# Three-product fp32 matmuls on one core: the bf16 product of each contraction block placed next to its two fp32r products

**Profile.** One profiled execution on the slowest core, in us unless ns is written; L12 is line 12 of the kernel. 1 busy time (PEld: TensorE's weight loads), 2 busy tenths in 40 slices (PEclk: granted clock), 3 DMA queues, 4 the chain that ended last, 5 costly groups with the idle time before them and its releaser, 6 DMA issues. The chain is left out here.

```text
span 1693.5 us, 30551 instructions
## 1 busy us (share of the span) xinstructions
PE 1492.2 (88%) x11512; PEld 1336.8 (79%) x11512; DVE 1131.0 (67%) x1743; ACT 891.5 (53%) x1699; POOL 289.7 (17%) x333
## 2 busy tenths in 40 slices
PE   6996999988878999989766679898898889789999
PEld 4876899977757999979666567777877778589998
DVE  4794677775665777747999955657566665357775
ACT  4343544555555555548766565454465464355443
POOL 3000311130002111127555400002100003031111
PEclk9998999989987999979899989999999989999999
DMA  7230455544712555524323322223434424145552
GB/s 282 100 125 25 156 194 190 183 149 117 191 67 100 181 193 192 181 86 166 121 100 103 122 99 100 100 100 125 162 125 146 140 101 149 50 150 181 193 190 83
DMA packets 35306, 233.58 MB, mean 138 GB/s; under 512 B 3840, under 2 KB 6912, under 8 KB 7936
## 3 DMA queue, kind: packets, MB, share of 16 engines
q1 hardware_dynamic: 30816, 223.75, 36.8%
q10 hardware_dynamic: 3216, 4.19, 1.5%
q0 software_dynamic: 1168, 4.20, 0.9%
HBM read 227.93 MB, written 4.19 MB: 137 GB/s over the span
## 5 line engine op out<-in xcount | busy, mean ns | idle before, releaser
L1420 DVE TENSOR_TENSOR w_lo<-raw,w_hi 128x1024 bf16<-128x1024 f32 x420 | 538.4, 1282 | 212.4 <-ACT w_hi L898 210.4
L898 ACT CAST w_hi<-raw 128x1024 fp32r<-128x1024 f32 x420 | 438.5, 1046 | 340.0 <-PE ps L367 165.1
L361 PE MATMUL ps<-xa_hi,w_hi 128*128 128x256 f32 x1680 | 450.6, 304 | 50.1 <-DVE xa_lo L1435 27.7
L362 PE MATMUL ps<-xa_lo,w_hi 128*128 128x256 f32 x1680 | 425.2, 289 | 0.0
L361 PEld LDWEIGHTS ps<-xa_hi,w_hi 128*128 128x128 f32 x1680 | 332.1, 198 | 63.6 <-DVE xa_lo L1435 34.5
L362 PEld LDWEIGHTS ps<-xa_lo,w_hi 128*128 128x128 f32 x1680 | 333.1, 198 | 0.7
L367 PE MATMUL ps<-xa_bf,w_lo 128*128 128x256 bf16 x1680 | 233.2, 285 | 45.1 <-DVE w_lo L1420 45.0
L367 PEld LDWEIGHTS ps<-xa_bf,w_lo 128*128 128x128 bf16 x1680 | 153.1, 102 | 78.5 <-DVE w_lo L1420 51.0
L361 PE MATMUL ps<-xb_hi,w_hi 128*128 128x256 f32 x704 | 192.4, 308 | 19.1 <-DVE xb_lo L1433 11.0
L362 PE MATMUL ps<-xb_lo,w_hi 128*128 128x256 f32 x704 | 179.5, 290 | 0.0
L361 PEld LDWEIGHTS ps<-xb_hi,w_hi 128*128 128x128 f32 x704 | 139.1, 198 | 30.9 <-issue 18.4
(11 more groups left out here) (276 smaller groups left out, 2378.2 us busy)
## 6 DMA issues: line engine op xcount, KB each, us to landing
raw<-weights SPq DMA_DIRECT2D x210, 1024.0 KB, 4.8
band<-arena ACTq DMA_DIRECT2D x1, 3072.0 KB, 34.0
arena<-band POOLq DMA_DIRECT2D x8, 256.0 KB, 3.3
arena<-gla_masks SPq DMA_DIRECT2D x1, 1088.0 KB, 15.2
H<-x_t SPq DMA_DIRECT2D x1, 1024.0 KB, 4.9
arena<-mem_t POOLq DMA_DIRECT2D x1, 1024.0 KB, 5.9
arena<-band POOLq DMA_DIRECT2D x8, 128.0 KB, 2.6
out_t<-H ACTq DMA_DIRECT2D x8, 128.0 KB, 2.0
```

The costliest lines, as they stand in the source:

```text
L361: mm(ps[:, bank, 0:T], w_hi[:, s, k], X.hi[:, k], start=k == 0, stop=False)
L362: mm(ps[:, bank, 0:T], w_hi[:, s, k], X.lo[:, k], start=False, stop=False)
L898: nc.scalar.copy(w_hi[:, j % HI_SLOTS].rearrange("p k n -> p (k n)"), raw[:, j // 2 % RING, j % 2]).then_inc(hi_done, 1)
L1420: TT(w_lo[:, j % HI_SLOTS].rearrange("p k n -> p (k n)"), raw[:, j // 2 % RING, j % 2], w_hi[:, j % HI_SLOTS].rearrange("p k n -> p (k n)" ...
```

**Old kernel.**

| | before |
|---|---|
| runs, us | 1695.38, 1696.86, 1696.87 |
| profiled execution, us | 1695.38 |
| its span, us | 1693.5 |
| PE busy, us (share) | 1492.2 (88%) |
| PEld busy, us (share) | 1336.8 (79%) |
| DVE busy, us (share) | 1131.0 (67%) |
| ACT busy, us (share) | 891.5 (53%) |
| POOL busy, us (share) | 289.7 (17%) |
| matmuls on PE | 11512 |
| mean granted TensorE clock | 0.939 of full |

**Reference program.**

```python
def first_block(x, ...):                 # DEPTH = 2
    h = x
    for layer in range(DEPTH):
        if layer < N_A:
            h = h + gla_mixer(rms_norm(h, a_norm[i]), ...)            # gated linear attention
        else:
            k_sh, v_sh = shared_kv(h, kv_norm, w_kv, k_norm)
            h = h + diff_mixer(rms_norm(h, b_norm[j]), k_sh, v_sh, ...)  # differential attention
        h = h + sqrelu_mlp(rms_norm(h, mlp_norm[layer]), mlp_w1[layer], mlp_w2[layer])
    return h

def second_block(x, mem, ...):           # DEPTH_2 = 1
    u = rms_norm_2(h, norm_mix[i])
    proj = u @ w_in[i]
    y_a = conformer_conv_branch(...) @ w_conv_out[i]
    y_b = ssd_branch(...) @ w_ssd_out[i]
    y_c = swa_branch(...) @ w_attn_out[i]
    h = h + (gates[..., 0, :] * y_a + gates[..., 1, :] * y_b + gates[..., 2, :] * y_c) @ w_mix_out[i]
    h = h + memory_cross_attention(rms_norm_2(h, norm_xattn[i]), rms_norm_2(mem, norm_mem[i]), ...)
    u = rms_norm_2(h, norm_mlp[i])
    return h + jnp.square(jax.nn.relu(u @ w_mlp_up[i])) @ w_mlp_down[i]

def reference(x, ...):
    return second_block(first_block(x, ...), mem_2, ...)
```

**Change tried.** In `chunk`, the eight bf16 matmuls, which stood in a second loop behind the sixteen fp32r matmuls, move into the first loop, so that the order is hi, lo, bf for each `k`. The wait for `w_lo` (`lo_done`) moves from between the two loops to the front of the chunk, and in a chunk that starts on new activations the wait for `bf` stands beside that for `lo`. In `half_chunk` both halves get the same order; before, the first half ran its eight fp32r matmuls and then four bf16, and the second half four bf16 and then eight fp32r. The bf16 matmuls that add the causal mask are treated likewise: in `diff_scores` each follows its own fp32 matmul, and in `quad` one matmul of 512 columns becomes four of 128, each behind the fp32 matmul that it adds to. The number of matmuls in the chunks, their operands and their shapes stay as they were.

```diff
@@ chunk
                 pe.wait_ge(hi_done, c + 1)
+                pe.wait_ge(lo_done, c + 1)
                 if not isinstance(c, int) or c >= banks:
                     pe.wait_ge(bank_free, c - banks + 1)
                 for k in range(KC):
                     if build is not None:
+                        pe.wait_ge(X.bf_done, KC * build + k + 1)
                         pe.wait_ge(X.lo_done, KC * build + k + 1)
                     mm(ps[:, bank, 0:T], w_hi[:, s, k], X.hi[:, k], start=k == 0, stop=False)
                     mm(ps[:, bank, 0:T], w_hi[:, s, k], X.lo[:, k], start=False, stop=False)
-                pe.wait_ge(lo_done, c + 1)
-                for k in range(KC):
-                    if build is not None:
-                        pe.wait_ge(X.bf_done, KC * build + k + 1)
                     last = mm(ps[:, bank, 0:T], w_lo[:, s, k], X.bf[:, k], start=False, stop=k == KC - 1)
                 last.then_inc(gemm_done, 1)
@@ half_chunk
                 pe.wait_ge(hi_done, c + 1)
+                pe.wait_ge(lo_done, c + 1)
                 pe.wait_ge(bank_free, c - BANKS + 1)
                 for n in range(2):
                     to = ps[:, bank, n * T:(n + 1) * T]
-                    if n == 0:
-                        for k in range(4):
-                            x, w = 4 * half + k, 4 * n + k
+                    for k in range(4):
+                        x, w = 4 * half + k, 4 * n + k
+                        if n == 0:
+                            pe.wait_ge(XB.bf_done, KC * build + x + 1)
                             pe.wait_ge(XB.lo_done, KC * build + x + 1)
-                            mm(to, w_hi[:, s, w], XB.hi[:, x], start=k == 0, stop=False)
-                            mm(to, w_hi[:, s, w], XB.lo[:, x], start=False, stop=False)
-                        pe.wait_ge(lo_done, c + 1)
-                        for k in range(4):
-                            x, w = 4 * half + k, 4 * n + k
-                            pe.wait_ge(XB.bf_done, KC * build + x + 1)
-                            mm(to, w_lo[:, s, w], XB.bf[:, x], start=False, stop=k == 3)
-                    else:
-                        for k in range(4):
-                            x, w = 4 * half + k, 4 * n + k
-                            mm(to, w_lo[:, s, w], XB.bf[:, x], start=k == 0, stop=False)
-                        for k in range(4):
-                            x, w = 4 * half + k, 4 * n + k
-                            mm(to, w_hi[:, s, w], XB.hi[:, x], start=False, stop=False)
-                            last = mm(to, w_hi[:, s, w], XB.lo[:, x], start=False, stop=k == 3)
+                        mm(to, w_hi[:, s, w], XB.hi[:, x], start=k == 0, stop=False)
+                        mm(to, w_hi[:, s, w], XB.lo[:, x], start=False, stop=False)
+                        last = mm(to, w_lo[:, s, w], XB.bf[:, x], start=False, stop=k == 3)
                 last.then_inc(gemm_done, 1)
@@ diff_scores
                     mm(s[:, c, 0:(t + 1) * P], d_q[rows, h, t * P:(t + 1) * P], d_k[rows, h, 0:(t + 1) * P],
                        start=True, stop=False)
-                for c in range(2):
                     last = mm(s[:, c, t * P:(t + 1) * P], ident_b[:], later_b[:], start=False, stop=True)
@@ quad
                         mm(ps[:, 5, i * P:(i + 1) * P], da_m[:, ...].to_broadcast([P, P]), upto_m,
-                           start=i == 0, stop=False)
-                    last = mm(ps[:, 5, :].rearrange("p (h l) -> p h l", h=4), later_b[:], ident_b[:].unsqueeze(1).to_broadcast([P, 4, P]),
-                              start=False, stop=True)
+                           start=True, stop=False)
+                        last = mm(ps[:, 5, i * P:(i + 1) * P], later_b[:], ident_b[:], start=False, stop=True)
                     last.then_inc(sa["c"], 1)
```

**After the run.** The kernel now needs 1.1% more time.

The changed kernel takes 1713.25 us in the median against 1696.86 us before, 16.4 us more; the ratio is 1.011 with a 95% interval of 1.0089 to 1.0131. It is slower, as forecast, but by a third of the 48 us that were forecast.

A forecast was written before the change was run, and what follows sets the result against it. The prediction took TensorE itself to bound a chunk, and summed 1697 + 55 (switches) - 10 (hidden) + 13 (w_lo wait) - 10 (earlier ends) = 1745 us, between 1692 and 1830, with chance 0.80 of slower.

The forecast's parts named there:

- the price of a switch: In the weight chunks: about 0.02 us per fp32r/bf16 pair; seven more pairs cost 0.14 us a chunk, times 394 chunks 55 us.
- the length of 0.36 us of the first fp32r matmul: In a weight chunk: looks dearer, but its start is recorded some 0.025 us after the last bf16 start, so mostly hidden.
- The step that hid too little: Chunks that fill waits of the attention and SSD stages were to hide perhaps 10 us of the 55 us of switches.
- The late wait for w_lo: At the front of each chunk: the wait holds back the whole chunk, at most 53 us, taken as 13 us.
- The earlier end on new activations: Chunks waiting for new activations end about seven bf16 steps sooner: 14 x 0.75, some 10 us saved.

**Why the prediction had the direction right and the size wrong.**

**The main cause of the measured 16.4 us is two costs of about the same size.** The first is that in `diff_scores` two score matmuls of 64 rows each no longer run side by side: with that reordering alone the kernel took 1707.2 us, a ratio of 1.0058 (1.0041 to 1.0075), about 10 us. The second is that the eight bf16 products of each chunk alternate with the fp32r ones: with that and the earlier wait for `w_lo` alone it took 1706.16 us, 1.0048 (1.0032 to 1.0065), about 8 us net of what the same order gives back in chunks on new activations. The new mask matmuls of `quad` alone made 0.9997 (0.9984 to 1.0011). The three differences from 1 add up to 0.0103, against 0.011 for the whole change.

**The step that was missing: the pair of score matmuls.** The prediction did not price `diff_scores` at all; its sum has terms for the weight chunks alone. A unit of `diff_scores` is the scores of one head for 128 of the tokens, against 128 or 256 keys: two fp32 matmuls of 64 rows each, every one of them two instructions, and two masks. The first 0.2 us of a unit of 256 keys, before (line 576) and after (line 564), show what ran in it:

```profile
446.94 0.49 PE L576 MATMUL ps<-arena 64*128 64x256 f32 x2
```

```profile
457.41 0.48 PE L564 MATMUL ps<-arena 64*128 64x256 f32 x1
```

Before, two instructions start within 0.007 us of each other, and two more 0.32 us later; after, the two of one half are 0.32 us apart and nothing runs beside them. So before, the halves ran side by side. In the trace before, the scores of both 64-row halves, four instructions, hold PE for 0.64 us until the masks start (256 keys); in the trace after, each half takes 0.63 us by itself, because a mask matmul over all 128 rows stands between them. The masks are a little dearer apart as well: 0.09 of the 0.72 us that such a unit grows by. A unit grows from 0.55 to 1.06 us (128 keys) or from 0.76 to 1.48 us (256 keys); at these lengths eight of each make 8 x 0.51 + 8 x 0.72 = 9.8 us. That it is the pairing and not the type is shown by two kernels whose masks are fp32 and add 1 in place of a large negative number, so that the block holds no bf16 instruction: in the old order 1704.01 us, in the new 1716.39 us. A cost of changing between 64 and 128 rows is not where most of the time went either: the mask starts 0.31 us after the last score instruction in both orders, and only the change back, from mask to score, shows one, 0.16 us where the second mask followed the first after 0.07. The Trainium skill, TensorEngine Tiling (Array Packing), Tiling Modes, Key Properties, says that different tiles of the array can load weights and multiply in parallel; the trace agrees for two 64-row tiles that are neighbours in program order (0.64 us for two, 0.63 us for one).

Nearly all of the lengthening was paid, although PE was idle for 16 of the 102 us of that stage. With the reordering of `diff_scores` alone, the sixteen blocks from first score to last mask grew by 11.6 us in the trace (the last four, at a granted clock of 0.50 in both kernels, by more than the others), the stage by 10.2 us, and PE's idle time in it fell only from 16.0 to 13.1 us. Up to some 2 us of the 10.2 may be the clock's: the granted clock of the stage fell from 0.87 to 0.84, as it did, with 2.4 us more, in a kernel that had the new order in the chunks on new activations alone. The waits behind the masks fit this. Who waited for the mask matmuls, in the kernel before:

```profile
  DVE arena L1633: 6.3, 9
```

and after:

```profile
  DVE arena L1619: 15.2, 12
```

This is VectorE's maximum over the scores, the next link of a chain (scores, maximum, exponential, difference, transpose, product): its wait for the masks grew from 6.3 to 15.2 us. The kernel has one place for the scores, and those of a unit wait until the exponentials of the unit before have read it. Idle time of PE on such a chain is waiting and not room.

**The step that was mis-sized: the price of a switch.** The prediction read about 0.02 us for a pair of switches, fp32r to bf16 and back, at the one pair that a chunk held, and multiplied by 7 more pairs and 394 chunks: 55 us. The period of a chunk in the MLPs went from 2.793 to 2.853 us (full) and from 2.780 to 2.853 us (half): 0.009 to 0.010 us for each added pair, and 298 x 0.060 + 96 x 0.073 = 24.9 us if every chunk paid it. The reading itself holds, though it hung on the third decimal: (0.82 - 0.27) / 5 as printed is 0.110 us, which would have left 0.01 us and not 0.02. The starts in the trace give 0.109 us a bf16 step and 0.019 us for the pair. Nor was the bf16 step, taken from another chunk, another one in the MLP chunk, as the last six of its eight bf16 matmuls show:

```profile
1613.74 0.82 PE L367 MATMUL ps<-xa_bf,w_lo 128*128 128x256 bf16 x6
```

What failed is carrying the price over from a run of eight bf16 matmuls to single ones. In the chunks before, the starts of the first and the second bf16 matmul are 0.122 us apart and the later ones 0.109 us, so 0.012 us of the 0.019 us of the old pair lie at a step that a single bf16 matmul between fp32r ones does not have. In the new order the three steps of a block take 0.357 us, where two fp32r steps of 0.119 us and a bf16 step of 0.109 us would take 0.347 us: 0.010 us a pair, and eight of these stand in place of one of 0.019 us. Whether the change of type itself or the order of the weight loads makes this price, no run separates. What the prediction did see rightly is that the length of 0.36 us of the first fp32r matmul is mostly no cost.

**The step that hid too little.** The prediction took 10 us of the 55 for hidden. With the products alone in the new order the kernel took some 8 us more, where the switches would make 24.9 us if nothing were hidden or given back. The three MLPs account for about that: 12.8 us of switches, less 4.6 us that the first chunk of each gave back (its last matmul starts 0.46 to 0.72 instead of 2.16 us after the last activation), are 8.2 us, and together they grew by 1.45 + 2.81 + 3.66 = 7.9 us. So most of the other 12 us, outside the MLPs, was hidden or given back. In the 191 us of the SSD projections this is seen in place: before, VectorE was busy for 180 us and PE for 138; with the products alone in the new order PE became 8 us busier and the stage no longer. For the stages ahead of them one profiled execution does not settle it.

**The late wait for w_lo.** The prediction added 13 us for waiting at the front of the chunk. In the changed kernel the waits put down to it fell from 45.0 to 14.4 us, with 25.5 us there that have no releaser, and all idle time ahead of the matmuls of `chunk` fell from 114.3 to 103.1 us. No sign of the 13 us is left; the wait by itself was not run.

**The earlier end on new activations** was forecast at 10 us, 14 chunks by 0.75 us. The sign was right: the new order in the sixteen such chunks alone took 1691.16 us, 0.9967 (0.9957 to 0.9977), 5.6 us less. In the first chunk of an MLP the gain was larger than forecast, the last matmul starting 0.72 instead of 2.16 us after the last activation, since the granted clock there, where PE had just waited 3 us for its operands, was 0.50, that is 1.2 GHz: a step is 0.21 us and not 0.11. For a cold array the Trainium skill, TensorE: Matmul & The Clock Gate, section "Wait — 56ns, not 53.3ns?", has one start per N / 1.2 GHz, an estimate of 0.213 us for 256 columns; the trace agrees, with eight steps in 1.72 us. In the profiled execution part of the gain went again in two stages that ran at a lower granted clock (0.84 for 0.87 in the differential attention, 2.4 us longer; 0.81 for 0.83 in the sixteen chunks behind the second MLP, 1.5 us longer); what lowered it stays open.

In sum, 55 - 10 + 13 - 10 was forecast; about 25 us of switches, of which some 8 us remained after what was hidden and given back, and 10 us of lost pairing, which had no term, were found.

**What to carry to other kernels.**

Before moving a matmul between two others, look at the rows that the neighbours use: matmuls over different halves of the rows may be running side by side, and the timeline tells it by four instructions in the time of two. Where alternating types is the question, a price read at the end of a run of eight need not hold for single matmuls between others: 0.019 us there was 0.010 us here. Take the period of a whole chunk, in the order that is asked about. Putting the last product of each block beside the others shortens the tail of a chunk that waits for its operand block by block; in chunks that wait for nothing it only pays switches.

**What the runs showed of the hardware that was not expected.**

- Two fp32 matmuls over 64 rows each, of 256 columns, started within 0.007 us of each other and took 0.64 us together, and 0.63 us each once a 128-row matmul stood between them.
- A pair of switches between fp32r and bf16 matmuls of 256 columns cost 0.010 us around a single bf16 matmul and 0.019 us around a run of eight, in chunks without waits.
- In such a run of eight the second bf16 matmul started 0.122 us after the first, and each later one 0.109 us after the one before.
- Behind a wait of some 3 us for the last activations the granted clock was 0.50, so that each step of the tail counted double (0.215 us for 0.109).
